# First attention of a two-block forward pass: the weighting of a pair cut into blocks of 128 queries, spread over a step, and its halves taken at the step's end

**Profile.** The page is one execution under the profiler, slowest core; times in us unless marked ns, Lnnn a source line. Parts: engine busy times, 40 slices in busy tenths (PEclk is TensorE's granted clock), DMA queues, the critical chain, the costliest instruction groups (busy, mean ns, idle before and its releaser), DMA issues.

```text
span 1620.6 us, 21424 instructions
## 1 busy us (share of the span) xinstructions
PE 1518.1 (94%) x6882; PEld 1184.9 (73%) x6882; DVE 924.2 (57%) x1300; ACT 575.8 (36%) x917; POOL 724.9 (45%) x366
## 2 busy tenths in 40 slices
PE   6989967999999999999988989999899999999997
PEld 4755634777888888888766778666787888888886
DVE  5299977468264554785568351666446655664121
ACT  3322256233231322342476332655223323232222
POOL 1589844434544444434323434535243444444442
PEclk7999979999999999989999999999999999999998
DMA  5588920135455554533323324311132333332332
GB/s 188 145 187 196 224 65 27 52 116 166 151 161 164 162 164 154 169 98 89 82 73 84 81 65 106 53 34 40 52 91 65 104 92 103 91 104 86 96 94 88
DMA packets 285060, 176.72 MB, mean 109 GB/s; under 512 B 43794, under 2 KB 269458, under 8 KB 282954
## 3 DMA queue, kind: packets, MB, share of 16 engines
q1 hardware_dynamic: 285002, 175.98, 39.1%
HBM read 173.29 MB, written 5.80 MB: 111 GB/s over the span
## 4 chain that ended last, share of the span: by engine, by line
PE 40%; issue 36%; POOL 13%; DVE 4%; DMA 3%; ACT 2%; SPq 1%; POOLq 0%; DVEq 0%; ACTq 0%
POOL WL L638 11%; PE ps L1823 11%; PE ps L1825 11%; PE ps L1824 11%; DMA vb<-bv_dram 2%; PE ps L2204 2%; POOL kvp L666 1%; PE ps L2044 1%; PE ps L2018 1%; PE ps L2215 1%; PE ps L2228 1%; DVE qs L1356 1%; DVE scanned L1348 1%; ACT LP L888 1%; DVE LP L1410 1%
## 5 line engine op out<-in xcount | busy, mean ns | idle before, releaser
L638 POOL TENSOR_TENSOR WL<-Wraw,WH 128x1024 fp32r<-128x1024 f32 (+2 forms) x239 | 572.6, 2397 | 797.9 <-ACT WH L760 797.9
L1823 PE MATMUL ps<-actH,WH 128*128 128x512 f32 x1256 | 502.9, 400 | 36.0 <-POOL WL L638 17.1
L760 ACT ACTIVATE WH<-Wraw 128x1024 fp32r<-128x1024 f32 (+2 forms) x239 | 246.1, 1031 | 728.7 <-PE ps L1825 635.5
L1825 PE MATMUL ps<-actH,WL 128*128 128x512 f32 x1256 | 491.6, 391 | 0.0
L1824 PE MATMUL ps<-actL,WH 128*128 128x512 f32 x1256 | 491.4, 391 | 0.0
L1823 PEld LDWEIGHTS ps<-actH,WH 128*128 128x128 f32 x1256 | 237.2, 189 | 116.8 <-issue 25.1
L1825 PEld LDWEIGHTS ps<-actH,WL 128*128 128x128 f32 x1256 | 237.2, 189 | 51.1
L1824 PEld LDWEIGHTS ps<-actL,WH 128*128 128x128 f32 x1256 | 237.6, 189 | 48.5 <-issue 1.9
L1823 PE MATMUL ps<-UH,WH 128*128 128x512 f32 x576 | 228.4, 397 | 10.2 <-DVE T L1677 4.1
L1825 PE MATMUL ps<-UH,WL 128*128 128x512 f32 x576 | 225.7, 392 | 0.0
L1824 PE MATMUL ps<-UL,WH 128*128 128x512 f32 x576 | 225.5, 391 | 0.0
(11 more groups left out here) (236 smaller groups left out, 1531.3 us busy)
## 6 DMA issues: line engine op xcount, KB each, us to landing
Wraw<-in_w_ff SPq DMA_DIRECT2D x64, 512.0 KB, 4.0
Wraw<-in_w_in SPq DMA_DIRECT2D x56, 512.0 KB, 4.0
wada<-in_w_ada SPq DMA_DIRECT2D x64, 384.0 KB, 4.1
Wraw<-in_w_up SPq DMA_DIRECT2D x44, 512.0 KB, 3.8
vb<-bv_dram SPq DMA_DIRECT2D x64, 256.0 KB, 4.5
Wraw<-in_w_down SPq DMA_DIRECT2D x16, 448.0 KB, 3.8
Wraw<-in_w_proj_rnn SPq DMA_DIRECT2D x16, 320.0 KB, 3.1
Wraw<-in_w_proj_mla SPq DMA_DIRECT2D x8, 512.0 KB, 3.9
```

Source lines behind the costliest of these rows:

```text
L638: nc.gpsimd.tensor_tensor(WL[slot][:, 0:kts, :], Wraw[slot][:, 0:kts, :], WH[slot][:, 0:kts, :].bitcast(F32), ALU.subtract).then_inc(s_lo, 1)
L760: A(WH[slot][:, 0:kts, :], Wraw[slot][:, 0:kts, :], ACT.Copy).then_inc(s_hi, 1)
L1823: MM(o, wh, ah, start=first, stop=False)
L1825: return MM(o, wl, ah, start=False, stop=last)
```

**Old kernel.**

| | us |
|---|---|
| median of 3 runs | 1622.53 (1620.39 to 1623.35) |
| the profiled execution, its own time | 1622.39 |
| its span in the profile | 1620.6 |
| first attention, first score to the output product's start | 221.85 to 293.08 |
| mean granted TensorE clock, share of full speed | 0.977 |

**Computes.**

```
h = rmsnorm(x) ;  aq, ak, av, bq, ..., cq, ck, cv = split(h @ w_in)
y_a = dilated_attention(aq, ak, av)      # 6 heads of 64
y_b = gla(...)                           # gated linear attention, 4 heads
y_c = moba_attention(cq, ck, cv)         # 6 heads of 64
x = x + concat(y_a, y_b, y_c) @ w_out
```

**Change tried.**

`a_weigh` gets a block i: it makes the 128 output columns of query block i from the key tiles 0 to i, and it waits only for the copies of that block. Blocks 0 and 1 stand where the whole weighting stood, block 2 behind scores 2, block 3 behind scores 3. The semaphore `a_weighted` still counts once per pair, behind block 3. On ScalarE the high half moves behind the copy of turned block 2, on VectorE the low half behind the reciprocals of block 3; on both it stands just ahead of the copy of turned block 3. In place of 8 products there are 20 per pair, with the same 2560 columns together. Numerically each column's sum has the same terms.

```diff
 ScalarE, a_step
-                    if p >= 2 and i == 1:
-                        pair_high("a", p - 2, actH)
                     if 1 <= i and 1 <= p:
                         a_turned(p - 1, i - 1)
+                if p >= 2:
+                    pair_high("a", p - 2, actH)
                 if p >= 1:
                     a_turned(p - 1, TB - 1)
 VectorE, a_step
-                    if p >= 2 and i == 2:
-                        pair_low("a", p - 2, actL, actH)
...
                 if p < PAIRS:
                     a_recips(p, TB - 1)
+                if p >= 2:
+                    pair_low("a", p - 2, actL, actH)
                 if p >= 1:
                     a_turned(p - 1, TB - 1)
 TensorE
-            def a_weigh(p):
+            def a_weigh(p, i):
 
-                pe.wait_ge(S("a_pt0"), TB * (p + 1))
-                pe.wait_ge(S("a_pt1"), TB * (p + 1))
-                if p > 0:
+                pe.wait_ge(S("a_pt0"), TB * p + i + 1)
+                pe.wait_ge(S("a_pt1"), TB * p + i + 1)
+                if p > 0 and i == 0:
                     pe.wait_ge(S("a_low"), p)
-                for k in range(TB):
+                t = slice(i * P, (i + 1) * P)
+                for k in range(i + 1):
                     for e in range(2):
                         q = slice(HEAD_DIM * e, HEAD_DIM * (e + 1))
-                        mm = MM(ps[q, 7, k * P:SEQ], Vt[:, p, k, q], PT[:, e, k, k * P:SEQ], start=(k == 0), stop=(k == TB - 1))
-                mm.then_inc(S("a_weighted"), 1)
+                        mm = MM(ps[q, 7, t], Vt[:, p, k, q], PT[:, e, k, t], start=(k == 0), stop=(k == i))
+                if i == TB - 1:
+                    mm.then_inc(S("a_weighted"), 1)
...
                     if p < PAIRS:
                         a_scores(p, i)
                     if i == 1 and p >= 2:
-                        a_weigh(p - 2)
+                        a_weigh(p - 2, 0)
+                    if i >= 1 and p >= 2:
+                        a_weigh(p - 2, i)
                     if i >= 1 and p >= 1:
                         a_turn(p - 1, i - 1)
...
-            a_weigh(PAIRS - 1)
+            for i in range(TB):
+                a_weigh(PAIRS - 1, i)
```

**Estimate beforehand.** It took the bound to be a chain of waits from engine to engine, with none full. Four steps at 1.46 us plus 0.6 in the tail, 6.4 us, gave 1616.0 us, in the range 1613.2 to 1619.6.

**Effect.** Change in run time: -0.46%.

The changed kernel takes 1614.72 us in the median of five runs (1613.23 to 1615.94), the kernel before 1622.53 (1620.39 to 1626.63): ratio 0.9954, 95% interval 0.9941 to 0.9966. Measured twice more beside the kernel before, the ratio was 0.9942 (0.9923 to 0.9962) and 0.9944 (0.9929 to 0.9958). The forecast was 1616.0, in the range from 1613.2 to 1619.6. The profiled execution took 1614.72 us itself, with a span of 1612.9.

A forecast was written before the change was run, and what follows sets the result against it.

The forecast's parts named there:

- The columns and the price of a block: Weighting on TensorE in the first attention: 0.218 us per block of 128 columns, 0.12 us per change of form.
- The step: First attention: each step falls from 10.20 to 8.74 us, as logits 3 start 1.46 us earlier.
- t0: First turn of the pair before, on TensorE: starts 1.67 us into the step, 3.20 before the change.
- s2: Third part of a step's scores, on TensorE: starts 2.04 us into the step, 3.57 before the change.
- t1: Second turn of the pair before, on TensorE: starts 3.66 us into the step, 4.42 before the change.
- s3: Last part of a step's scores, on TensorE: starts 4.25 us into the step, 5.01 before the change.
- The tail: Stretch behind step 5 up to the output product: 9.44 us before the change, 0.6 us less after.
- w0: First weighting block of the pair two back, on TensorE: starts 0.90 us into the step, 0.61 in the tail.
- The clock: TensorE stretch at 1.2 GHz costs 1.6 us: without it 1614.4, with a second 1617.6; inside the forecast's 0.76 chance.
- Rival 1: VectorE becomes the bound at the step's end: steps of 9.2 to 9.5 us, 1618.5 us in all; chance 0.16.
- Rival 2: Short weighting blocks don't overlap between heads: 0.218 us more per block, 1626.2 us in all; chance 0.08.
- Rival 4: High half late, first weighting block waits for the low half every step: 0.3 us a step; no chance of its own.

The follow-up runs named there:

- the filled kernel: Kernel before plus eight unread 128-column products in TensorE's 1.84 us wait near the end of steps 2 to 5: 1619.51 us, ratio 0.9986.
- low_twice: Changed kernel with the low half of each pair written twice at its new place: 1618.02 us, one execution.
- the two runs with short blocks: Kernel before with 20 products of 128 columns in place of 8, at the old place: 1623.89 us; with the eight unread products added: 1619.35 us.
- the halves alone: Kernel before with only the high and low halves moved as in the change, weighting whole at its old place: 1620.73 us, ratio 0.9985.
- the kernel with three low halves: Changed kernel with the low half of each pair written three times at its new place: 1622.13 us, one execution.
- the two parts: Changed kernel with the weighting in two parts, blocks 2 and 3 together behind scores 3: 1613.93 us, ratio 0.9949.

**Why the prediction came out as it did.**

**The columns and the price of a block: right in kind, a few hundredths low.** 0.218 us a block with 0.12 for a change of form gave 0.77 for a part of three; the rows show 0.81 (258.65 to 259.46). A part of four takes 1.03 (263.05 to 264.08), so a block is 0.22 and the change of form about 0.15. Ten blocks up to the output product take 2.39 (281.93 to 284.32) where the forecast had 2.30. The rule of the Trainium skill that a change of tiling mode drains TensorE (TensorEngine Tiling (Array Packing), Key Properties) agrees with the trace in that a part costs more than its columns. Taken as the whole account it would have made the kernel slower; it became 7.8 us faster, as idle time paid for the drains.

**The step: right within 0.02.** Forecast and measured, offsets from the step's first score: t0 1.67 and 1.66, s2 2.04 and 2.02, t1 3.66 and 3.68, s3 4.25 and 4.26, logits 3 5.42 and 5.42, the second t3 8.18 and 8.20, the step 8.74 and 8.76. What made this possible is that nearly every one of these times came from the gap between two rows at the same pair of instructions, and only their order was new. A little luck is in it: each part of the weighting took 0.04 more than forecast, and its first started 0.05 earlier (0.85 into the step and not 0.90). The wait at the end shrank to 0.54 (the forecast had about 0.7), and VectorE's logits begin 1.02 into the step, as forecast.

**The tail: right in its mechanism, too large in its size.** 0.37 us less in place of 0.6. w0 starts at 0.65 and not 0.61, pair 5's blocks at 6.68 and not 6.53, and they take 2.39 and not 2.30: each part's few hundredths add up there, with no wait to take them in.

**The clock: this is the term of the sum that was missed.** The prediction kept step 3's stretch in its sum ("the fall may not come: 1614.4" stood among the variants) and so took 1.46 off that step, where the trace shows 3.04 (11.80 to 8.76). The measured 1614.72 lies at that variant, 0.3 from it; of this closeness the cancelling of the two differences around the stage is luck. The stretch was there in both traces of the kernel before and in none of three after, and the filled kernel loses it too. The prediction had read that TensorE waited 1.84 us ahead and that the wait would shrink, and still left the stretch in the sum. The sum of the stage with it: 3 x 1.45 + 3.04 + 0.37 = 7.8, as measured.

**Rival 1** (VectorE as the bound) did not come: VectorE is busy 7.93 of 8.76 us and waits 0.61 for scores 3. But the cover is thin: low_twice lost 0.53 of 0.7 us. The cover that decides is not one of the two that the prediction added up for VectorE (0.04 ahead of logits 2, 0.67 ahead of logits 3; with the low half made twice VectorE still waited 0.53 for scores 3) but w0's wait for the low half, which the prediction had at 0.29 (ready at 0.61, w0 at 0.90) and the rows at 0.20. **Rival 2** is excluded by the two runs with short blocks. **Rival 4** has nothing for it: w0 waits for no low half in steps 2 to 5.

**What to carry to other kernels.**

Where a step is a ring, a chain of waits over several engines that closes on itself in the next step, ask of each piece of work on it who needs its result within this step; what nobody needs goes behind the work that another engine waits for, cut as finely as its readers' order allows. Forecast it by moving gaps between rows, not durations, and then look for the next buffer with one copy: here the bank that all pairs share turns a late half into a wait of the next weighting. A wait of TensorE costs more than its length if the clock falls behind it. Where a trace shows such a stretch, forecast both cases for a change that shortens the wait ahead of it, and say which one the sum takes and why.

**What the runs showed of the hardware.**

A wait of 1.84 us at the end of step 2 was followed by a stretch at 1.2 GHz in step 3, in both traces of the kernel before, at 1.6 us each time. The same wait at the end of steps 3, 4 and 5 was followed by none there. With products nobody reads in that wait the stretch was gone, the stage took 1.9 us less and the kernel 2.5 in the median, with more work on TensorE. With a wait of 1.25 us (the halves alone) step 3 had none either, but the tail had one; so had the tail of the kernel with three low halves, behind a wait of 2.03 us. In the eight traces in which no wait of TensorE between step 2 and the output product is over 0.96 us (three of the changed kernel, two with each block ahead of its turn, the two parts, the two filled kernels) there is no such stretch. With longer waits it came in some places and not in others, and no run shows what decides that.

Short blocks in place of long ones made no difference at 2.4 GHz (2.40 us a weighting against 2.38), but beside the same wait of 1.84 us the one trace of them has more of those stretches, with steps of 12.26 and 13.20 us. It is the trace of the slowest of ten executions, so whether the two are linked stays open.

A change of form of the array costs TensorE about 0.15 us here, an estimate from the rows above (a part of three blocks takes 0.81, one of four 1.03).
